# Expert rows gathered in pairs by single-pass products, and scattered as high and low halves

**Trace summary.** How to read it: one execution, slowest core, us unless ns; L and a number is a source line. 1 busy time by engine, 2 the same in 40 slices (tenths; PEclk the granted TensorE clock), 3 DMA queues, 4 the chain that set the end, 5 groups by cost and what they waited for, 6 DMA issues and landing times.

```text
span 2400.5 us, 30433 instructions
## 1 busy us (share of the span) xinstructions
PE 2306.0 (96%) x12590; PEld 1851.4 (77%) x12590; DVE 1720.8 (72%) x1801; ACT 1349.5 (56%) x1346; POOL 19.1 (1%) x40
## 2 busy tenths in 40 slices
PE   7989999989899999999999999998998999998998
PEld 7867998886676676776676767675878998887997
DVE  6455554556688888888888888886776875776874
ACT  3433443343477676767667776675455654455663
POOL 2000000000000000000000000000000000000000
PEclk9999999987899999999999999999999999999999
DMA  8534555421599898989999999995423555323552
GB/s 310 192 105 141 193 186 190 162 95 53 193 338 367 317 376 318 375 323 370 349 344 347 344 350 341 354 338 214 140 88 123 188 182 192 130 105 107 192 178 86
DMA packets 99585, 557.94 MB, mean 232 GB/s; under 512 B 8960, under 2 KB 9136, under 8 KB 54128
## 3 DMA queue, kind: packets, MB, share of 16 engines
q1 hardware_dynamic: 96576, 546.41, 62.4%
q0 software_dynamic: 2864, 9.51, 1.2%
HBM read 554.83 MB, written 1.05 MB: 232 GB/s over the span
## 4 chain that ended last, share of the span: by engine, by line
PE 89%; DVE 6%; ACT 3%; issue 1%; DMA 0%; SPq 0%; DVEq 0%; ACTq 0%
PE bank L520 41%; PE bank L620 19%; PE bank L619 19%; PE bank L801 1%; ACT w_high L1141 1%; DVE ring_r L1607 1%; PE bank L815 1%; PE bank L573 1%; PE bank L829 1%; DVE arena_r L1910 1%; PE bank L742 1%; ACT xT_r L1352 1%; PE bank L938 1%; PE bank L558 0%; PE bank L958 0%
## 5 line engine op out<-in xcount | busy, mean ns | idle before, releaser
L1607 DVE TENSOR_TENSOR ring_r<-ring,w_high 128x2048 fp32r<-128x2048 f32 x519 | 1186.3, 2290 | 422.8 <-ACT w_high L1141 421.9
L1141 ACT ACTIVATE w_high<-ring 128x2048 fp32r<-128x2048 f32 x519 | 992.3, 1915 | 459.9 <-PE bank L520 459.7
L620 PE MATMUL bank<-w_high,arena_r 128*96 128x512 f32 (+1 forms) x2088 | 823.5, 394 | 0.0
L520 PE MATMUL bank<-w_high,arena_r 128*96 128x512 f32 (+1 forms) x1736 | 690.8, 398 | 12.1 <-issue 5.2
L619 PE MATMUL bank<-ring_r,arena_r 128*96 128x512 f32 (+1 forms) x1736 | 680.6, 392 | 0.0
L620 PEld LDWEIGHTS bank<-w_high,arena_r 128*96 128x96 f32 (+1 forms) x2088 | 357.4, 171 | 126.0
L520 PE MATMUL bank<-xT_r,w_high 128*128 128x256 f32 x1440 | 406.1, 282 | 12.9 <-DVE arena_r L1910 6.1
L520 PE MATMUL bank<-arena_r,w_high 128*128 128x256 f32 x1440 | 413.0, 287 | 0.0
L520 PE MATMUL bank<-xT_r,ring_r 128*128 128x256 f32 x1440 | 405.1, 281 | 0.0
L520 PEld LDWEIGHTS bank<-w_high,arena_r 128*96 128x96 f32 (+1 forms) x1736 | 291.1, 168 | 125.9 <-issue 17.4
L619 PEld LDWEIGHTS bank<-ring_r,arena_r 128*96 128x96 f32 (+1 forms) x1736 | 291.8, 168 | 106.8 <-issue 1.9
(11 more groups left out here) (284 smaller groups left out, 1505.7 us busy)
## 6 DMA issues: line engine op xcount, KB each, us to landing
ring<-in_moe_up SPq DMA_DIRECT2D x224, 1024.0 KB, 4.8
ring<-in_moe_w_out SPq DMA_DIRECT2D x112, 1024.0 KB, 4.9
ring<-in_w_up SPq DMA_DIRECT2D x44, 1024.0 KB, 4.8
ring<-in_ffn_up SPq DMA_DIRECT2D x22, 1024.0 KB, 4.8
ring<-in_w_down SPq DMA_DIRECT2D x22, 1024.0 KB, 4.8
ring<-in_ret_vg SPq DMA_DIRECT2D x16, 1024.0 KB, 4.8
ring<-in_w_attn SPq DMA_DIRECT2D x12, 1024.0 KB, 5.3
ring<-in_ffn_w_out SPq DMA_DIRECT2D x11, 1024.0 KB, 4.8
```

Source lines behind the costliest of these rows:

```text
L520: ins = nc.tensor.matmul(*args, **kw)
L620: return nc.tensor.matmul(o, xl, wh, start=False, stop=stop)
L1141: nc.scalar.activation(w_high[:, i % HIGHS, :], ring[:, i % SLOTS * SLOT:(i % SLOTS + 1) * SLOT], ACT.Copy)\
L1607: tt(ring_low[:, at], ring[:, at], w_high[:, i % HIGHS, :].bitcast(F32), ALU.subtract)\
```

**Timings so far.**

- median of 3 runs: 2401.14 us (2397.73 to 2402.06)
- the profiled execution's own time: 2402.26 us
- its span in the profile: 2400.5 us
- TensorE products busy: 2306.0 us (96%)
- VectorE busy: 1720.8 us (72%)
- ScalarE busy: 1349.5 us (56%)
- HBM read: 554.83 MB, 232 GB/s over the span
- mean granted TensorE clock: 0.976

**Task.**

```python
def swiglu(x, w_in, w_out):
    gate, up = jnp.split(x @ w_in, 2, axis=-1)
    return (jax.nn.silu(gate) * up) @ w_out

def moe_swiglu(x, w_router, w_in, w_out):
    b, s, d = x.shape
    xt = x.reshape(b * s, d)
    logits = (xt @ w_router).astype(jnp.float32)
    top_val, top_idx = lax.top_k(logits, TOP_K)
    top_w = jax.nn.softmax(top_val, axis=-1)
    gates = jnp.sum(jax.nn.one_hot(top_idx, N_EXPERTS, dtype=jnp.float32) * top_w[..., None], axis=1)
    gates = gates.astype(x.dtype)
    y = jnp.zeros_like(xt)
    for e in range(N_EXPERTS):
        y = y + gates[:, e:e + 1] * swiglu(xt, w_in[e], w_out[e])
    return y.reshape(b, s, d)
```

**Patch.** The normed token rows are rounded once to a high half (`tok_high`, ScalarE) and a low half (`tok_low`, VectorE). The choice matrices of two experts lie side by side as float32r, and one gather for the pair multiplies each half of the rows by both, 192 columns at a time, in single-pass products. It fills four tiles instead of two for each expert and stands ahead of the first expert and within the down product of every second one (`k == 8`), but not of the last. The two choice matrices are turned behind group 2 of the first expert of a pair. The first expert's products wait for the gathered tiles one by one. An expert's rows are kept as `rows_high` (ScalarE) and `rows_low` (VectorE), and the scatter adds two single-pass products for each of its four tiles. The gates are copied to `gate_e` for the pair. The diff without the declarations and the `crowd` part:

```diff
@@ -82,7 +82,7 @@
 
 
 AHEAD = 3
-SCATTER_AT, CHOOSE_AT, GATHER_AT = 1, 2, 4
+SCATTER_AT, TURN_AT, CHOOSE_AT, GATHER_AT = 1, 2, 2, 8
 EXPERT_CHUNKS = 4 * EG + len(EXPERT_ROWS)
 PAIR_TURN = dict(chunk=2 * EXPERT_CHUNKS, tile=2 * (3 * EG + 3), sum=2 * 6)
 assert PAIR_TURN["chunk"] % SLOTS == 0 and PAIR_TURN["chunk"] % HIGHS == 0
@@ -203,7 +203,7 @@
         ones_row = sb("ones_row", S)
         x_tok = sb("x_tok", TB, D)
         y_tok = sb("y_tok", TB, D)
-        xflat, x_high = sb_two("xT", KT * S)
+        xflat, xflat_r = sb_two("xT", KT * S)
         gain = sb("gain", GAINS)
         par = sb("par", LAYERS, PARS)
         gate_bias = sb("gate_bias", LAYERS, 4)
...
@@ -246,7 +247,7 @@
             return flat if len(shape) == 1 else flat.rearrange(f"p ({' '.join(names)}) -> p {' '.join(names)}", **sizes)
 
         xT = xflat[:].rearrange("p (k t) -> p k t", k=KT)
-        x_high = x_high[:].rearrange("p (k t) -> p k t", k=KT)
+        x_high = xflat_r[:].rearrange("p (k t) -> p k t", k=KT)
         x_low = piece(13824, KT, S, of=arena_r)
 
 
@@ -270,12 +271,13 @@
         sb_w, sb_keep, sb_e, sb_size = [piece(6144 + i * 1536, 4, 3 * P) for i in range(4)]
 
 
-        chosen_high, chosen_low = [piece(i * 2 * KT * CAP, 2, KT, CAP, of=arena_r) for i in range(2)]
+        chosen_high, chosen_low = [piece(i * 2 * KT * CAP, KT, 2, CAP, of=arena_r) for i in range(2)]
         e_high, e_low = [piece(4 * KT * CAP + i * ET * CAP, ET, CAP, of=arena_r) for i in range(2)]
-        choice = xflat[:, 0:4 * CAP].rearrange("p (i b j) -> p i b j", i=2, b=TB)
-        choiceT = xflat[:, 512:1024].rearrange("p (i b t) -> p i b t", i=2, b=TB)
+        tok_high, tok_low = [piece(8448 + i * TB * D, TB, D, of=arena_r) for i in range(2)]
+        rows_high, rows_low = [piece(12544 + i * D, D, of=arena_r) for i in range(2)]
+        choice = xflat_r[:, 0:4 * CAP].rearrange("p (b i j) -> p b i j", b=TB, i=2)
+        choiceT = xflat_r[:, 512:1024].rearrange("p (i b t) -> p i b t", i=2, b=TB)
         h_tok = xflat[:, 1024:2048].rearrange("p (i n) -> p i n", i=2)
-        rows_e = junk
 
 
         VA, VM = AT_D + 1, ML_D + 1
...
@@ -790,21 +794,27 @@
             nc.tensor.matmul(bank[:, 16:32], suffix[:, 1, :], rank[:].rearrange("p b e -> p (b e)"),
                              start=True, stop=True).then_inc(flow.tile_ready, 1)
 
-            def gather(i):
+            def gather():
 
                 pe.wait_ge(flow.choice_ready, n["choice"].next())
-                for half in range(2):
+                for j in range(4):
                     bank = open_tile()
-                    for q in range(4):
-                        f = 4 * half + q
+                    for q in range(2):
+                        f = 2 * j + q
                         for b in range(TB):
-                            last = nc.tensor.matmul(bank[:, q * CAP:(q + 1) * CAP], x_tok[:, b, f * P:(f + 1) * P],
-                                                    choice[:, i, b, :], start=(b == 0), stop=(b == TB - 1))
+                            for t in (tok_high, tok_low):
+                                last = nc.tensor.matmul(bank[:, q * 2 * CAP:(q + 1) * 2 * CAP], t[:, b, f * P:(f + 1) * P],
+                                                        choice[:, b, :, :].rearrange("p i j -> p (i j)"),
+                                                        start=(b == 0 and t is tok_high), stop=(b == TB - 1 and t is tok_low))
                     last.then_inc(flow.tile_ready, 1)
-                bank = open_tile()
-                for b in range(TB):
-                    last = nc.tensor.transpose(bank[0:CAP, b * P:(b + 1) * P], choice[:, i, b, :], ident[:])
-                last.then_inc(flow.tile_ready, 1)
+
+            def turn_choices():
+
+                for i in range(2):
+                    bank = open_tile()
+                    for b in range(TB):
+                        last = nc.tensor.transpose(bank[0:CAP, b * P:(b + 1) * P], choice[:, b, i, :].bitcast(F32), ident[:])
+                    last.then_inc(flow.tile_ready, 1)
 
             def scatter(i, down_done):
 
@@ -812,14 +822,16 @@
                 acc = open_sums(4)
                 for b in range(TB):
                     for h in range(2):
-                        nc.tensor.matmul(acc[2 * b + h][:], choiceT[0:CAP, i, b, :], rows_e[0:CAP, h * HALF:(h + 1) * HALF],
-                                         start=True, stop=True).then_inc(flow.sum_ready, 1)
-
-            def expert(i, gathered, before=None):
+                        cols = slice(h * HALF, (h + 1) * HALF)
+                        nc.tensor.matmul(acc[2 * b + h][:], choiceT[0:CAP, i, b, :], rows_high[0:CAP, cols],
+                                         start=True, stop=False)
+                        nc.tensor.matmul(acc[2 * b + h][:], choiceT[0:CAP, i, b, :], rows_low[0:CAP, cols],
+                                         start=False, stop=True).then_inc(flow.sum_ready, 1)
+
+            def expert(i, before=None, follow=True):
 
                 hidden, turned = {}, {}
-                pe.wait_ge(flow.tile_taken, gathered)
-                following = None
+                gathered = n["tile"].value
 
                 def turn_over(g):
 
@@ -832,13 +844,15 @@
                     turned[g] = n["tile"].value
 
                 for g in range(EG):
-                    for _ in range(2):
+                    for up in range(2):
                         bank = open_tile()
                         for part in range(2):
                             w = slot()
                             for kk in range(4):
                                 k = 4 * part + kk
-                                last = mm3(bank[0:CAP, :], (chosen_high[:, i, k, :], chosen_low[:, i, k, :]), w,
+                                if i == 0 and g == 0 and not up and k % 2 == 0:
+                                    pe.wait_ge(flow.tile_taken, gathered - 3 + k // 2)
+                                last = mm3(bank[0:CAP, :], (chosen_high[:, k, i, :], chosen_low[:, k, i, :]), w,
                                            slice(kk * HALF, (kk + 1) * HALF), k == 0, k == KT - 1)
                         last.then_inc(flow.tile_ready, 1)
                     hidden[g] = n["tile"].value
@@ -846,9 +860,8 @@
                         turn_over(g - 1)
                     if g == SCATTER_AT and before is not None:
                         scatter(1 - i, before)
-                    if g == GATHER_AT:
-                        gather(1 - i)
-                        following = n["tile"].value
+                    if g == TURN_AT and i == 0:
+                        turn_choices()
                 acc = open_sums(2)
                 k = 0
                 for kt in EXPERT_ROWS:
@@ -856,6 +869,8 @@
                         turn_over(EG - 1)
                     if k % 4 == 0:
                         pe.wait_ge(flow.tile_taken, turned[k // 4])
+                    if k == GATHER_AT and i == 1 and follow:
+                        gather()
                     w = slot()
                     for kk in range(kt):
                         for h in range(2):
@@ -864,13 +879,14 @@
                             if k == ET - 1:
                                 last.then_inc(flow.sum_ready, 1)
                         k += 1
-                return following, n["sum"].value
+                return n["sum"].value
 
             assert n["chunk"].value == MOE
-            gather(0)
-            gathered, down_done = n["tile"].value, None
+            pe.wait_ge(tok_split, TB)
+            gather()
+            down_done = None
             for e in range(EXPERTS):
-                gathered, down_done = expert(e % 2, gathered, down_done)
+                down_done = expert(e % 2, down_done, e < EXPERTS - 1)
             scatter((EXPERTS - 1) % 2, down_done)
             assert n["sum"].value == MOE_SUMS
 
...
@@ -1228,6 +1242,9 @@
             n["sum"].more(4)
             hand_over()
             normed_blocks(xT)
+            for b in range(TB):
+                act.wait_ge(x_ready, 2 * TB + b + 1)
+                nc.scalar.activation(tok_high[:, b, :], x_tok[:, b, :], ACT.Copy).then_inc(tok_rounded, 1)
 
 
             n["tile"].next()
@@ -1238,15 +1255,18 @@
             n["tile"].next()
             hand_over()
 
-            def gathered(i):
-                for j in range(2):
+            def gathered():
+                for j in range(4):
                     bank = arrived()
-                    nc.scalar.activation(chosen_high[:, i, 4 * j:4 * j + 4, :].rearrange("p k j -> p (k j)"),
+                    nc.scalar.activation(chosen_high[:, 2 * j:2 * j + 2, :, :].rearrange("p k i j -> p (k i j)"),
                                          bank[:, 0:4 * CAP], ACT.Copy).then_inc(flow.part_ready, 1)
-                bank = arrived()
-                act.wait_ge(flow.tile_taken, n["tile"].value - 1)
```

(121 more changed lines are left out.)

**Estimate beforehand.** TensorE was taken to set the pace in the expert stage, as long as the weight feed keeps up. Terms: 20.3 + 14 + 1.5 - 0.7 - 2 - 1 = 32 us less, or 2369 us, range 2359 to 2384.

**After the run.** New time over old: 0.9928, so faster.

The changed kernel takes 2383.93 us (2383.4 to 2385.93, four runs) against 2401.6 us for the kernel before (2397.73 to 2405.53): ratio 0.9928, 95% interval 0.9911 to 0.9945, about 18 us faster. The forecast was 32 us faster, 2369.

What follows compares the result with a forecast made beforehand.

Steps and rivals of the forecast that it cites:

- TensorE sets the pace: Expert stage: TensorE busy 119.85 of 120 us, so time taken from it should come off the end nearly whole.
- The gather: Gathers on TensorE: four instead of nine, 3.5 us each and 6 for the first, 16.5 in all, 20 us less.
- The scatter: Scatters on TensorE: 64 single-pass products at 0.23 us spacing, 14.7 us instead of 30.7, about 13 to 15 less.
- the sum for waits: On the path in the expert stage: small waits at boundaries and gathers, engines only two chunks ahead, 2 us added.
- the last subtraction: The last expert's subtraction, on the path, 0.7 us added.
- TensorE's time for turning: Choices turned on TensorE eight times, not nine: 0.3 us less.
- The first expert's earlier start: First expert starts after the first tiles and no longer waits for the turned choice: 1.5 us less.
- The feed of weights: Weight feed in the expert stage, the limit to watch: share rises from 0.94 to 0.97, 1 us taken off the gain.

**Why the prediction was right in direction and wrong in size.**

- **What made the kernel faster: the gather and the scatter hold TensorE for less time.** The forecast said that TensorE sets the pace and that its saved time reaches the end. It does: TensorE was busy 119.85 of 120 us before and 119.31 after, and a pair of experts went from 253.6 to 248.4 us. The whole kernel went from 2401.6 to 2383.93 us, 17.7 us where 32 were forecast. With the new gather alone, and the scatter in full precision as before, it took 2388.56 us against 2402.05: the gather brings about 13.5 us of it and the scatter about 4.
- **The gather was forecast at 16.5 us for four, and took 17.0** against 36.9 us for the nine before. One gather for a pair takes 3.71 us, one for a single expert took 3.74: 32 instructions in both cases, at about 0.11 us. The Trainium skill, TensorE: Matmul & The Clock Gate, section LDWEIGHTS (loading the stationary operand), has a weight load take its columns over 1.2, in ns, which makes an estimate of 107 ns for 128 columns; the trace agrees, with 3.55 us from a gather's first product to the one behind its 32, or 111 ns each. The same page, section Back-to-back issue gap, has columns over 2.4 plus 2.5 ns for a product by itself, an estimate of about 82 ns for 192 columns. By the first rule the number of weight loads sets this gather, and the pair halves the number. No run varied the columns alone.
- **The scatter, with an expert's rows as high and low halves, was forecast at 13 to 15 us less on TensorE; it came to about 12**, by 1.95 us for one where 3.5 was. (The forecast's own figures, 30.7 less 14.7, would have given 16.) But only about 4 us reached the end: with the scatter alone back in full precision the kernel took 2388.56 us. The forecast took a shorter stay on TensorE as won. VectorE's four additions of an expert's rows take 2.7 us either way, and behind them stand its weight splits; with the halves TensorE waits for those 1.5 us more in the stage, and 3.4 us more ahead of the last scatter. That scatter then gains nothing: it took 3.75 us with the halves, at a granted clock of 0.50, and 3.67 in full precision, at 1.00. So 7 x 1.5 us, less 1.5, 3.4 and 0.1, leave about 5.5; the second block, 734.1 us with the halves and 732.3 without, takes 1.8 of them, for a reason that no run shows.
- **The step that failed is the sum for waits: 2 us at boundaries and gathers, and 0.7 us for the last subtraction.** TensorE's waits in the stage, counted from 640 us of the span, grew by 13.2 us, from 5.2 to 18.4.
  - *6.8 us for the turned choices.* The forecast counted only TensorE's time for turning (0.3 us less). Before, a choice was turned behind a gather of 3.6 us, in which VectorE read the up product's bank (at 820.0 in a gather from 818.5 to 822.1). Now two are turned in a row in a plain group: five tiles on four banks, so the next product needs the bank of the up product, which VectorE reads only after a 2.29 us weight split. That is 1.7 us in each of four pairs.
  - *The same spot holds a second cause, hidden by the first.* ScalarE's copy of a turned choice waits 2.1 us for VectorE's tile split, and ScalarE's next weight rounding stands behind it. With the choices in two groups the bank wait went, but ScalarE waited eight times, not four, TensorE's waits for weight splits rose from 4.3 to 17.1 us, and the kernel took 2390.89 us, slower. Four kernels with the edit of the next point separate the two: it alone took 2379.39 us, with the choices in two groups 2386.86, with the rounding ahead of the copy but both choices in one group 2380.8, no gain, and with both 2373.3 us. Only in the last were the bank wait gone and the waits for weight splits at 4.3 us.
  - *3.6 us ahead of the last scatter.* The rows of the last expert are now split by VectorE, and two weight splits of the next block, 4.49 us together, stand ahead of it; before, ScalarE alone prepared these rows beside them. With the two splits moved into idle time behind the norm the wait fell from 6.2 to 4.2 us and the kernel took 2379.39 us, 4.5 less. So they are 2.0 of the 3.6 us. The rest was not taken apart; the split of the rows itself, 1.28 us for the two, is new on the path and was forecast at 0.7.
- **The first expert's earlier start was forecast at 1.5 us, and was worth next to nothing.** Its first product comes 5.7 us behind the gather's start, where it came 8.8 us behind before, and the 1.5 us wait for the turned choice is gone. But the weights are not split sooner: TensorE then waits 1.95 us for a weight split, 1.10 before, and from the first product to 640 us the granted clock is 0.85, where it was 1.00. By then TensorE is 17.1 us behind the gather's start at the point that it reached after 17.8 us before, and the shorter gather alone was to bring 1 us.
- **The feed of weights was not the limit.** The forecast took 1 us off for it, with a share rising to 0.97. The share was 0.94 to 0.95 after, and no wait of TensorE or ScalarE in the stage names a DMA. In the kernel at 2373.3 us TensorE was busy 943.65 of 948 us of the stage at a share of 0.95: it still set the pace.
- **The rest.** In the traces the second block's first product starts 1670.2 - 1647.5 = 22.7 us earlier in the changed kernel. With both causes at the turned choices removed and the two splits moved, at 2373.3 us, 28 of the forecast 32 us are there. In its trace the first product of the second block starts 1670.2 - 1638.8 = 31.4 us earlier than before the change, but that block then takes 734.0 us against 730.3. That block takes 734.1 in the changed kernel, 732.3 to 734.5 in the others, though its code is the same but for the moved splits. In the stretch from 500 to 600 us behind its start the granted clock is 0.95 after the change and 0.97 before; over the whole block it reads 0.98 in both. There is one trace of the kernel before, and no run isolates this, so these 3 to 4 us stay unexplained.

**What to carry to other kernels.**

Work taken off the pacing engine also takes away the time in which the others caught up: before a removed or shortened piece is counted as won, list what VectorE and ScalarE did under it, and what now stands between it and the next weight split. Where an engine must wait for another one's increment (a copy kept in order behind it), put its next feeding instruction ahead of that wait, and count the tiles that one group opens against the banks. When an edit takes away a wait that the profile names and the time does not fall, look for a second path of the same length to the same place: here turning the choices in two groups alone lost 7 us, the rounding put first alone gave nothing, and both together gave 6 us.

**What the runs showed of the hardware.**

A single-pass product with 192 moving columns, paired with a weight load of 128 columns, is spaced 0.11 us, as is each of the two records of a full-precision product with 96 columns before: pairing two experts' columns cost no time. At 512 columns the single-pass products are spaced 0.231 us at a granted clock of 1.00. The Trainium skill, TensorE: Matmul & The Clock Gate, section Back-to-back issue gap, gives for an isolated gap columns over 2.4 plus 2.5 ns, about 216 ns, 15 ns less than here; its figure of 131 ns for a sustained stream at 512 columns is not seen in this kernel's float32r streams, and the measurement decides.

Behind its wait the last scatter ran at different clocks. In the changed kernel (wait 6.2 us) and in the five others with high and low rows (3.8 to 6.1 us) its eight single-pass products were spaced 0.43 us, at a granted clock of 0.50 (the level of 1.2 GHz). Behind 2.8 us, with the scatter in full precision, the granted clock was 1.00, and in the kernel before, behind 2.7 us, 0.68. At 0.50 the eight products take 3.75 us, as long as the full-precision scatter at 1.00; no run isolates what set the clock there.
